# Expert weights of a mixture-of-experts decoder layer loaded in 2 MB units with 16 KB runs

## What was changed

Items are loaded in pairs, as units of 2 MB with one semaphore wait each, so that eight units hold what 16 items held. For gate and up, partition p of a unit gets the rows 2p and 2p + 1 of 256 rows, 16 KB in one run; for down it gets the rows 4p to 4p + 3 of 512 rows, also 16 KB. Before, a partition got one row of 8 KB, or two rows of 4 KB that lie 128 rows apart. So that channels meet their weights, the rows of x for the gather are written with even and odd channels of each 256 apart (`by_unit`, `every_second`), and the activations are turned with every fourth channel in a block. Unit 0 lies in one stretch of the extra memory (`extra_whole`), unit 1 in two pieces that are loaded apart, with 8 KB runs. A unit's slot is refilled when its second item is read.

```diff
--- before.py
+++ after.py
@@ -138,6 +138,7 @@
 FILL = {1: 0, 2: 1, 4: 2, 5: 3, 7: 4, 8: 5, 10: 6, 11: 7}
 PER_EXPERT = 12
 ESLOTS = 16
+UNITS = ESLOTS // 2
 ROUND = 4 * PER_EXPERT
 
 
@@ -313,12 +314,14 @@
         cmax, over, lim4 = view(m2 + 798 + T, 1), view(m2 + 799 + T, 1), view(m2 + 800 + T, 4)
 
         assert 804 + T <= 2 * AW
-        extra = [view(a, 2048) for a in (a_memT, a_memv, a_lg, a_tail + D)]
+        assert a_lg == a_memv + 2048
+        extra = [view(a, 2048) for a in (a_memv, a_lg, a_memT, a_tail + D)]
+        extra_whole = view(a_memv, 4096)
         yo = view(a_tail, 3, D)
 
 
         landed = [sem(f"landed{s}") for s in range(RING)]
-        landed_extra = [sem(f"landed_extra{i}") for i in range(4)]
+        landed_extra = [sem(f"landed_extra{i}") for i in range(2)]
         s_const = sem("s_const")
         s_ident = sem("s_ident")
         s_x0 = sem("s_x0")
@@ -522,14 +525,16 @@
             m %= ESLOTS
             return extra[m] if m < 4 else ring[:, (NPRE + m - 4) % RING, :]
 
-        def expert_landed(m):
-            m %= ESLOTS
-            return landed_extra[m] if m < 4 else landed[(NPRE + m - 4) % RING]
+        def unit_landed(u):
+            u %= UNITS
+            return landed_extra[u] if u < 2 else landed[(NPRE + 2 * u - 4) % RING]
 
         def item_arrived(eng, r, m):
 
-            base = 0 if m % ESLOTS < 4 else LBASE[(NPRE + m % ESLOTS - 4) % RING]
-            eng.wait_ge(expert_landed(m), 48 * r + (16 * (m // ESLOTS) + 16 + base))
+            u = m // 2
+            base = 0 if u % UNITS < 2 else LBASE[(NPRE + 2 * (u % UNITS) - 4) % RING]
+            parts = 2 if u % UNITS == 1 else 1
+            eng.wait_ge(unit_landed(u), 48 * parts * r + (16 * parts * (u // UNITS + 1) + base))
 
         def w_lo(p):
 
@@ -545,6 +550,12 @@
                 eng.wait_ge(s_dn, p + 1)
             else:
                 eng.wait_ge(s_wused, 3 * (p // 4) + p % 4 + 1)
+
+        def by_unit(v):
+            return v.rearrange("p (u s q) -> p u s q", u=DC // 2, s=2)
+
+        def every_second(v):
+            return v.rearrange("p (u q s) -> p u s q", u=DC // 2, s=2)
 
         WPIECES = 2 * 12
         gate_rows = w_gate_up[0]
@@ -596,22 +607,27 @@
                     c = (cache_mem_k if what == "mk" else cache_mem_v)[0, i].rearrange("m h e -> m (h e)")
                     sp.dma_start(two, c.rearrange("(k p) n -> p k n", p=P)).then_inc(done, 16)
 
-            def item_load(e0, m):
-
-                k, i = item_of(m)
+            def unit_load(e0, u):
+
+                k, i = item_of(2 * u)
                 e = e0 + k
-                dst, done = expert_slot(m), expert_landed(m)
                 if i < 8:
-                    src = gate_rows[bass.ds(e, 1), i * P:(i + 1) * P, :].rearrange("a p n -> (a p) n")
-                    sp.dma_start(dst, src).then_inc(done, 16)
+                    src = gate_rows[bass.ds(e, 1), i * P:(i + 2) * P, :].rearrange("a (p s) n -> p (a s) n", s=2)
                 else:
-                    src = down_rows[bass.ds(e, 1), (i - 8) * 2 * P:(i - 7) * 2 * P, :].rearrange(
-                        "a (k p) n -> p (a k) n", p=P)
-                    sp.dma_start(dst.rearrange("p (k n) -> p k n", k=2), src).then_inc(done, 16)
-
-            def item_read(k0, m):
-
-                k, i = item_of(m)
+                    src = down_rows[bass.ds(e, 1), (i - 8) * 2 * P:(i - 6) * 2 * P, :].rearrange(
+                        "a (p s v) n -> p (a s) (v n)", s=2, v=2)
+                w, done = u % UNITS, unit_landed(u)
+                if w == 1:
+                    for s in range(2):
+                        sp.dma_start(expert_slot(2 * w + s), src[:, s, :]).then_inc(done, 16)
+                else:
+                    first = (NPRE + 2 * w - 4) % RING
+                    dst = extra_whole if w == 0 else ring[:, first:first + 2, :].rearrange("p a n -> p (a n)")
+                    sp.dma_start(dst, src.rearrange("p s n -> p (s n)")).then_inc(done, 16)
+
+            def unit_read(k0, u):
+
+                k, i = item_of(2 * u + 1)
                 k += k0
                 if i < 7:
                     sp.wait_ge(e_wu, 7 * k + (i + 1))
@@ -624,28 +640,26 @@
 
             def round_loads(e0, before):
 
-                for m in range(ROUND):
-                    if m < ESLOTS:
-                        item_read(before, m + ROUND - ESLOTS)
+                for u in range(ROUND // 2):
+                    if u < UNITS:
+                        unit_read(before, u + ROUND // 2 - UNITS)
                     else:
-                        item_read(before + 4, m - ESLOTS)
-                    item_load(e0, m)
-
-
-            sp.wait_ge(s_sc, H + MH)
-            item_load(0, 0)
+                        unit_read(before + 4, u - UNITS)
+                    unit_load(e0, u)
+
+
             sp.wait_ge(s_av, H + MH)
             sp.wait_ge(s_mst, 32)
-            item_load(0, 1)
-            item_load(0, 2)
+            unit_load(0, 0)
             sp.wait_ge(s_sat, 4)
-            item_load(0, 3)
-            for i in range(RING):
+            unit_load(0, 1)
+            for i in range(0, RING, 2):
                 reader_done(sp, NPRE + i - RING)
-                item_load(0, 4 + i)
-            for m in range(ESLOTS, ROUND):
-                item_read(0, m - ESLOTS)
-                item_load(0, m)
+                reader_done(sp, NPRE + i + 1 - RING)
+                unit_load(0, 2 + i // 2)
+            for u in range(UNITS, ROUND // 2):
+                unit_read(0, u - UNITS)
+                unit_load(0, u)
             with sp.Fori(1, NX // 4) as r:
                 round_loads(r * 4, (r - 1) * 4)
 
@@ -923,8 +937,8 @@
                 b = (4, 6, 2)[t]
                 if t == 0:
                     act.wait_ge(s_xz, 1)
-                nc.scalar.copy(x3[:, t, 0, :] if t < 2 else xs3[0:n, :], psf[0:n, 512 * b:512 * b + D]).then_inc(
-                    s_x1, 1)
+                nc.scalar.copy(by_unit(x3[:, t, 0, :] if t < 2 else xs3[0:n, :]),
+                               every_second(psf[0:n, 512 * b:512 * b + D])).then_inc(s_x1, 1)
             for t, (_, n) in enumerate(TCH):
                 act.wait_ge(s_xr, t + 1)
                 nc.scalar.copy(x3[:, t, 1, :] if t < 2 else mid_s[0:n, :],
@@ -1378,8 +1392,10 @@
                 n = TCH[t][1]
                 b = (4, 6, 2)[t]
                 dve.wait_ge(s_x1, t + 1)
-                nc.vector.tensor_tensor(rest[:, t, :] if t < 2 else rest_s[0:n, :], psf[0:n, 512 * b:512 * b + D],
-                                        x3[:, t, 0, :] if t < 2 else xs3[0:n, :], ALU.subtract).then_inc(s_xr, 1)
+                nc.vector.tensor_tensor(by_unit(rest[:, t, :] if t < 2 else rest_s[0:n, :]),
+                                        every_second(psf[0:n, 512 * b:512 * b + D]),
+                                        by_unit(x3[:, t, 0, :] if t < 2 else xs3[0:n, :]),
+                                        ALU.subtract).then_inc(s_xr, 1)
 
             rest_of(0)
             dve.wait_ge(s_rt_out, 2)
@@ -1965,7 +1981,8 @@
 
             def turn_act():
                 for q in range(4):
-                    ins = tp(ps[:, 2, P * q:P * q + P], act_[:, P * q:P * q + P], ident)
+                    rows = act_[:, :].rearrange("p (c s) -> p s c", s=4)
+                    ins = tp(ps[:, 2, P * q:P * q + P], rows[:, q, :], ident)
                 ins.then_inc(e_at, 1)
 
             def down(r, k):
```

## The computation

```python
def moe_ffn(x, w_router, b_router, w_gate_up, b_gate_up, w_down, b_down):
    logits = (xf @ w_router + b_router)
    top_logit, top_idx = lax.top_k(logits, TOP_K)          # 4 of 32
    gates = jax.nn.softmax(top_logit, axis=-1)
    ...
    def expert_block(args):
        xblk, e = args
        gu = xblk @ w_gate_up[e] + b_gate_up[e]            # w_gate_up[e]: 1024 x 2048
        g, u = jnp.split(gu, 2, axis=-1)
        g = jnp.minimum(g, SWIGLU_LIMIT)
        u = jnp.clip(u, -SWIGLU_LIMIT, SWIGLU_LIMIT)
        act = (u + 1.0) * g * jax.nn.sigmoid(SWIGLU_ALPHA * g)
        return act @ w_down[e] + b_down[e]                 # w_down[e]: 1024 x 1024
    ...
```

## The kernel as it stood

| what | value |
|---|---|
| time, median of 3 runs | 1349.03 us (1348.48 to 1349.17) |
| profiled execution | 1350.86 us, its span 1349.1 us |
| TensorE (PE) busy | 1244.1 us, 92% of the span |
| weight loads of TensorE (PEld) busy | 574.2 us, 43% |
| VectorE (DVE) / ScalarE (ACT) busy | 373.9 us / 203.5 us |
| moved by DMA | 485.10 MB, mean 360 GB/s |
| 1 MB loads of gate and up weights | 256, issued from line 606 |
| 1 MB loads of down weights | 128, issued from line 610 |
| mean granted TensorE clock | 0.975 of full speed |

### One profiled run, no edit

One profiled execution on the slowest core, in us unless ns is written; L12 is line 12 of the kernel. 1 busy time (PEld: TensorE's weight loads), 2 busy tenths in 40 slices (PEclk: granted clock), 3 DMA queues, 4 the chain that ended last, 5 costly groups with the idle time before them and its releaser, 6 DMA issues.

```text
span 1349.1 us, 16942 instructions
## 1 busy us (share of the span) xinstructions
PE 1244.1 (92%) x6536; PEld 574.2 (43%) x6536; DVE 373.9 (28%) x923; ACT 203.5 (15%) x335; POOL 39.0 (3%) x62
## 2 busy tenths in 40 slices
PE   7998999989979999999999898989899898989986
PEld 6994456577643343343323233332323233332323
DVE  3645532345353022122120202112130212202123
ACT  4443221121220110110101011010101011010001
POOL 2201000010010000000000000000000000000001
PEclk7998999899989999999999999999999999999999
DMA  9974774389669999999999999999999999999994
GB/s 328 253 252 166 211 243 182 138 308 350 254 266 412 416 418 415 422 414 422 414 419 417 417 419 415 422 414 421 415 418 418 416 421 414 422 414 420 415 417 164
DMA packets 103206, 485.10 MB, mean 360 GB/s; under 512 B 8865, under 2 KB 9205, under 8 KB 69793
## 3 DMA queue, kind: packets, MB, share of 16 engines
q1 hardware_dynamic: 99296, 469.47, 87.9%
q0 software_dynamic: 3872, 15.12, 3.5%
HBM read 479.40 MB, written 5.17 MB: 359 GB/s over the span
## 4 chain that ended last, share of the span: by engine, by line
PE 48%; SPq 24%; DMA 20%; DVE 4%; issue 2%; ACT 1%; DVEq 0%; ACTq 0%
PE ps L1949 16%; SPq L606 12%; SPq L610 12%; PE ps L1566 11%; DMA late<-in_w_gate_up_dram 9%; DMA ring<-in_w_gate_up_dram 9%; PE ps L1599 5%; PE ps L1981 4%; PE ps L1997 3%; DMA ring<-in_w_down_dram 2%; PE ps L1735 1%; PE ps L1920 1%; DMA ring<-in_w_in_dram 1%; PE ps L1865 1%; PE ps L1765 1%
## 5 line engine op out<-in xcount | busy, mean ns | idle before, releaser
L1949 PE MATMUL ps<-ring,arena 128*64 128x512 f32 x1536 | 367.0, 602 | 20.3 <-DMA ring<-in_w_gate_up_dram 20.0
L1468 DVE TENSOR_TENSOR arena<-arena,ps 128x264 f32<-128x264 f32 x128 | 55.2, 431 | 577.4 <-PE ps L1997 577.4
L1949 PEld LDWEIGHTS ps<-ring,arena 128*64 128x64 f32 x1536 | 96.1, 136 | 216.8 <-issue 133.1
L1981 PE MATMUL ps<-ring,arena 128*64 128x512 f32 x768 | 174.0, 597 | 15.0 <-DMA ring<-in_w_down_dram 15.0
L1981 PEld LDWEIGHTS ps<-ring,arena 128*64 128x64 f32 x768 | 52.0, 136 | 124.2 <-issue 92.8
L1949 PE MATMUL ps<-late,arena 128*64 128x512 f32 x384 | 92.4, 604 | 1.9 <-DMA late<-in_w_gate_up_dram 1.6
L946 ACT ACTIVATE arena<-arena 128x512 f32<-128x512 f32 x32 | 20.2, 632 | 472.1 <-DVE arena L1451 472.1
L1997 PE MATMUL ps<-arena 128*128 128x264 f32 x256 | 91.2, 438 | 0.0
L1566 PE MATMUL ps<-arena,ring 128*128 128x256 f32 x384 | 85.5, 380 | 0.7 <-ACT arena L915 0.7
L1997 PEld LDWEIGHTS ps<-arena 128*128 128x128 f32 x256 | 38.1, 188 | 103.8 <-issue 103.8
L1599 PE MATMUL ps<-x_split,w_split 128*128 128x264 f32 x384 | 75.0, 297 | 6.1 <-DVE arena L990 3.9
(11 more groups left out here) (303 smaller groups left out, 986.4 us busy)
## 6 DMA issues: line engine op xcount, KB each, us to landing
ring<-in_w_gate_up_dram SPq DMA_DIRECT2D x192, 1024.0 KB, 23.9
ring<-in_w_down_dram SPq DMA_DIRECT2D x96, 1024.0 KB, 18.8
late<-in_w_gate_up_dram SPq DMA_DIRECT2D x48, 1024.0 KB, 20.6
late<-in_w_down_dram SPq DMA_DIRECT2D x24, 1024.0 KB, 23.6
arena<-in_w_gate_up_dram SPq DMA_DIRECT2D x16, 1024.0 KB, 17.5
ring<-in_w_in_dram SPq DMA_DIRECT2D x12, 1024.0 KB, 16.2
ring<-in_cache_mem_k_dram SPq DMA_DIRECT2D x8, 1024.0 KB, 7.2
ring<-in_cache_mem_v_dram SPq DMA_DIRECT2D x8, 1024.0 KB, 10.1
```

What stands on the lines that cost most here:

```text
L1468: nc.vector.tensor_tensor(xT[:, c, :], xT[:, c, :], ps[:, 2 + c % 2, 0:T], ALU.add).then_inc(e_y_out, 1)
L1949: ins = mm(ps[64 * j:64 * j + 64, 6 * a + gu, :], x, w[:, D * gu + 512 * j:D * gu + 512 * j + 512], start=(c < 0), stop=(c == 7), skip_gro ...
L1981: ins = mm(ps[64 * j:64 * j + 64, 4 + half, :], x, w[:, kk, 512 * half:512 * half + 512], start=(m == 0), stop=(m == 7), skip_group_check= ...
```

## A guess before measuring

The prediction took weight transfers to bound the experts; -19 us for longer runs, +2.5 at the start and +1.8 at the end gave about -15 us, so 1334 us, in a range of 1326 to 1346.

## On the chip

The kernel now needs 1.2% less time.

The changed kernel takes 1333.37 us (median of 4 runs, 1332.78 to 1334.78) against 1349.1 us, a ratio of 0.9882 with a 95% interval of 0.9865 to 0.9899: 1.2% or 15.7 us faster. The profiled execution has a span of 1331.4 us; 2 us of its difference from the span before arose ahead of the experts, whose first matmul starts at 394.40 instead of 396.38 us.

A forecast was written before the change was run, and what follows sets the result against it.

The forecast's parts named there:

- Transfers bound the experts: Expert weight stream, 560 to 900 us: DMA engines always busy at 417 GB/s, TensorE busy 320 of 340 us, about 6% to give.
- The rate depends on the run: Expert weight transfers: 411 GB/s with 4 KB packets, 422 with 8 KB, assumed 428 with 16 KB.
- 8 ns a packet: Cost per packet on a DMA engine, from 2.55 against 2.485 us a MiB; assumed to go on falling the same way.
- its 19 us: Saving on expert weights: gate and up from 636 to about 629 us, down from 326 to 314 us, all on the path.
- This rival: Expert weight stream: half as many, twice as large transfers set the rate; 427 GB/s with old rows, 1333 to 1336 us; no chance given.
- 2.5 us at the start: Start of the experts: no refill until two items are read, so the stream starts some 2.5 us later.
- 1.8 us at the end: End of the experts: two items instead of one left to multiply after the awaited down weights, 1.8 us more.
- Strided copies and turns: Copies of x and turns of activations: small and run beside the transfers; no time given.
- The slower case: Expert weights: 16 KB runs bring nothing or move at 411 GB/s, about 1371 us; chance of any slower time 0.09.

## Review

### Why the prediction was right

The main cause of the measured 15.7 us is the longer contiguous run: transfers bound the experts, and 402.7 MB of expert weights move at 427 instead of 418 GB/s. The change does two things at once: it loads two items of 1 MB as one unit of 2 MB with one wait, and it deals the rows so that a partition gets one contiguous run of 16 KB instead of runs of 8 or 4 KB. The longer run is worth 20.9 us, and the coarser unit takes 5.2 us of it back. Five kernels put it into one table. The rate is the bytes moved between 560 and 1240 us over 680 us; the fourth column is 402.7 MB at that rate, and the last what is left of the measured time.

| kernel | runs, gate and up / down | rate, GB/s | 402.7 MB take, us | measured, us | rest, us |
|---|---|---|---|---|---|
| before, 1 MB items | 8 KB / 4 KB | 417.8 | 963.8 | 1349.1 | 385.3 |
| 2 MB units, old rows | 8 KB / 4 KB | 417.8 | 963.8 | 1354.3 | 390.5 |
| 2 MB units in 1 MB halves | 8 KB / 8 KB | 421.8 | 954.6 | 1346.6 | 392.0 |
| 2 MB units, old rows for gate and up | 8 KB / 16 KB | 423.7 | 950.3 | 1341.6 | 391.3 |
| the change, 2 MB units | 16 KB / 16 KB | 427.3 | 942.3 | 1333.4 | 391.1 |

- **Transfers bound the experts.** The prediction read this from DMA engines that are always busy beside a TensorE that is idle for 6% of the stretch. It held. With every matmul kept, but with two of the eight units loading only an eighth of their bytes (22% fewer in all, so that the values are no longer the layer's), the kernel took 1277.7 us in a single run, and TensorE was busy for all of the 680 us between 560 and 1240 us; the changed kernel is 55.7 us above that. The gain of 15.7 us never came near this second bound.
- **The rate depends on the run.** The prediction took 411 GB/s at 4 KB and 422 at 8 KB from the trace of before, and assumed 428 at 16 KB by carrying a cost for each packet further. This was an assumption without a row at 16 KB, and it held. A stretch of 14 us with only 16 KB packets moved 430 GB/s with the long runs for the down weights alone and 426 in the changed kernel; over 680 us the changed kernel, where an eighth of the weights still has 8 KB runs, moved 427. The runs also give the price. Let a byte and a packet each cost a fixed time on one of the 16 engines (completion writes left out). From 45,940 data packets and 284.09 MB before to 35,009 and 286.82 MB with 8 KB runs throughout, a packet comes to 9.2 ns; from there to 20,039 and 290.58 MB in the changed kernel it comes to 9.2 ns again, and with packets that cost nothing 435 GB/s would be reached. The other two kernels of the table fit this within 0.02%. By this estimate 16 KB runs move 428 GB/s. The prediction had 8 ns a packet, and so its 19 us came out somewhat small. With the old rows in the new units the kernel took 1354.3 us, 20.9 us more than the change, so the runs are worth 20.9 us where 19 were forecast: 12.7 us by the down weights (326 to 314 us was forecast, 12) and 8.2 us by gate and up (7 forecast). The Trainium skill, in "DMA: Bandwidth & Descriptors", section "Why small descriptors are slow (HBM only)", tells of a fixed overhead for each packet inside the DMA engine. The trace agrees that there is such a price, 9.2 ns by the estimate above. The section also says that packing consecutive descriptors into one packet is only worth it up to descriptors of 256 B. Here the runs themselves became longer, and from 8 to 16 KB that was still worth 8.2 us. The same page, in "Where 436 GB/s comes from", puts the ceiling of the ports at 435 GB/s. By that ceiling the 427 GB/s of the changed kernel leave some 2%; no run here went beyond 16 KB.
- **It is not the number of transfers.** This rival would have given the same gain for another reason, and the traces before and after alone can't tell it apart, as the change does both. With half the transfers and the old runs 284.08 MB moved in 680 us, against 284.09 MB before. With as many transfers as before and 8 KB runs the rate was 421.8. Nor is it the order of the rows in memory: 8 KB packets moved at 422 GB/s between 732 and 756 us whether one transfer took consecutive rows (the kernel before), every second row (the units in 1 MB halves), or the rows p and p + 128 for each partition (long runs for the down weights alone).
- **The coarser unit costs.** The prediction gave 2.5 us at the start, as the first refill waits until two items are read, and 1.8 us at the end, as two items are left to multiply after the last awaited landing, 4.3 in all. The units alone cost 5.2 us (1354.3 against 1349.1): 3.2 us until the last awaited weights, and 1.7 us for the second item after them, 3.65 us instead of 1.94. In the 30 us from the first expert matmul on, 9.23 instead of 10.40 MB move, and from then on both kernels stay 1.1 MB apart, which is 2.7 us. So both terms were right, 2.7 us for 2.5 and 1.7 for 1.8. Another 0.5 us arise before the last awaited weights and 0.3 us lie in the rest of the time; what causes them stays open.
- **Strided copies and turns cost next to nothing.** The prediction called them small. The copies of x that read every second element take 1013 ns (ScalarE) and 1218 ns (VectorE), as before. The turns take longer on TensorE, as below, but TensorE has time to spare while the weights are loaded, and only the last of the 32 turns, behind the last awaited weights, is sure to lie on the chain: 0.68 instead of 0.59 us.
- **The slower case didn't come.** The prediction's way to a slower time was that 16 KB runs bring nothing, or move at 411 GB/s. It was a real stake: without the new order of rows the same units took 1354.3 us, 0.4% more than the kernel before. But 16 KB runs moved no slower than 8 KB runs anywhere, 426 to 430 GB/s against 422.

The sum was -19 + 2.5 + 1.8, about -15 us and 1334; measured was -20.9 + 5.2, -15.7 us and 1333.4. The mechanism was right in its main steps. That the total is only 1 us off owes something to luck, as the forecast gain was 1.9 us too small and the forecast cost 0.9 us too small, and the two partly cancel.

### What to carry to other kernels

Where transfers bound a stage and all DMA engines are busy, compare the rates of stretches that differ in the length of a run: a difference of 2 or 3% there points to a price per packet, and rows can often be dealt to partitions so that each gets consecutive ones, if the other operand's channels are put in the same order. Price the larger unit apart from the longer run: it delays the first refill and the work after the last landing, and here it brought nothing by itself. A queue that waits long for free buffers is no loss while the DMA engines stay busy.

### What the runs showed of the hardware

The turns read every fourth f32 of a row as TensorE's stationary operand. Their weight loads took longer, and the matmuls behind them a little. First the kernel with 2 MB units and the old rows, with contiguous turns (min/median/max ns):

```profile
L1986 PEld LDWEIGHTS ps<-arena x128: 137/140/145, 426.9 to 1323.3; 128*128 128x128 f32 x128
L1986 PE MATMUL ps<-arena x128: 272/273/332, 426.9 to 1323.4; 128*128 128x128 f32 x128
```

and the changed kernel, with strided ones:

```profile
L1985 PEld LDWEIGHTS ps<-arena x128: 195/212/220, 426.4 to 1302.2; 128*128 128x128 f32 x128
L1985 PE MATMUL ps<-arena x128: 283/285/388, 426.4 to 1302.3; 128*128 128x128 f32 x128
```

A step of 16 bytes made the weight load 72 ns longer, 140 to 212 ns, and 128 of them 9 us in all, nearly all hidden here. The Trainium skill, in "SBUF — State Buffer", section "Door 1: The DMA port swizzle (why `[64,N]` ≈ `[32,N]`)", tells of lines of 16 bytes, and of a penalty when each access goes to another line, with four f32 to a line. The trace agrees: with every access in another line the weight load took 212 instead of 140 ns.
